# A transformer layer rewritten from token-major to feature-major, with its input resident on chip

**Profiler page.** The page is one execution under the profiler, slowest core; times in us unless marked ns, Lnnn a source line. Parts: engine busy times, 40 slices in busy tenths (PEclk is TensorE's granted clock), DMA queues, the critical chain, the costliest instruction groups (busy, mean ns, idle before and its releaser), DMA issues.

```text
span 1089.3 us, 13254 instructions; the slowest of 8 cores (1075.8 to 1089.3 us)
## 1 busy us (share of the span) xinstructions
PE 857.6 (79%) x4052; PEld 364.0 (33%) x4052; DVE 522.3 (48%) x745; ACT 487.0 (45%) x740; POOL 145.6 (13%) x272
## 2 busy tenths in 40 slices
PE   0144888776957578888888767799999899998988
PEld 0132333333522112222222224454444344443432
DVE  1032365646322323425243456536547756586568
ACT  3034556653114667888878633334430144302420
POOL 9400126100000000000000070301130130301000
PEclk9977989988987569999999978899999899999989
DMA  9995178711153000000000079321350431303004
GB/s 185 159 195 147 16 101 108 115 40 44 45 183 116 0 1 1 1 1 1 1 1 1 1 179 178 56 33 19 61 77 1 78 54 25 39 1 59 1 39 194
DMA packets 58178, 69.57 MB, mean 64 GB/s; under 512 B 8448, under 2 KB 48128, under 8 KB 57984
## 3 DMA queue, kind: packets, MB, share of 16 engines
q0 software_dynamic: 40896, 38.03, 24.3%
q1 hardware_dynamic: 17216, 30.70, 8.4%
HBM read 97.28 MB, written 9.44 MB: 98 GB/s over the span
## 4 chain that ended last, share of the span: by engine, by line
PE 62%; ACT 11%; DVE 10%; issue 7%; DMA 6%; POOL 2%; ACTq 0%; SPq 0%; DVEq 0%; POOLq 0%
PE ps_all L689 9%; PE ps_all L676 8%; PE ps_all L705 8%; PE ps_all L601 4%; PE ps_all L658 4%; PE ps_all L629 4%; PE ps_all L485 4%; DMA arena<-w_ada 3%; PE ps_all L632 3%; PE ps_all L631 3%; PE ps_all L630 3%; PE ps_all L440 2%; ACT arena L777 2%; PE ps_all L538 2%; ACT arena L869 2%
## 5 line engine op out<-in xcount | busy, mean ns | idle before, releaser
L869 ACT ACTIVATE arena<-ps_all 128x1024 bf16<-128x1024 f32 (+1 forms) x168 | 156.0, 961 | 18.4 <-PE ps_all L602 18.3
L689 PE MATMUL ps_all<-arena 128*128 128x512 bf16 x528 | 121.8, 389 | 8.0 <-DVE arena L1201 8.0
L705 PE MATMUL ps_all<-arena 128*128 128x512 bf16 x528 | 118.9, 385 | 4.9 <-DVE arena L1201 4.9
L937 ACT ACTIVATE arena<-arena 128x1536 f32<-128x1536 f32 x22 | 32.6, 1483 | 193.2 <-DVE arena L1195 193.2
L676 PE MATMUL ps_all<-arena 128*128 128x512 bf16 x528 | 118.5, 380 | 0.5 <-DVE arena L1147 0.5
L1246 POOL DMA_DIRECT2D arena<-w_gate x48 | 25.6, 589 | 571.8 <-DVE arena L1096 429.6
L485 PE MATMUL ps_all<-arena 128*128 128x512 bf16 x336 | 85.2, 404 | 1.0 <-ACT arena L755 1.0
L601 PE MATMUL ps_all<-arena 64*128 64x512 bf16 (+1 forms) x168 | 64.8, 387 | 19.0 <-ACT arena L854 11.7
L689 PEld LDWEIGHTS ps_all<-arena 128*128 128x128 bf16 x528 | 52.3, 100 | 74.5 <-issue 16.0
L440 PE MATMUL ps_all<-ident,arena 128*128 128x128 f32 x192 | 37.5, 346 | 50.1 <-DVE arena L994 29.4
L705 PEld LDWEIGHTS ps_all<-arena 128*128 128x128 bf16 x528 | 50.9, 99 | 72.5 <-issue 16.3
(11 more groups left out here) (126 smaller groups left out, 1263.5 us busy)
## 6 DMA issues: line engine op xcount, KB each, us to landing
arena<-w_ada POOLq DMA_DIRECT2D x96, 128.0 KB, 10.7
arena<-xin SPq DMA_DIRECT2D x24, 512.0 KB, 9.4
yout<-arena SPq DMA_DIRECT2D x12, 512.0 KB, 2.7
arena<-w_down POOLq DMA_DIRECT2D x22, 256.0 KB, 7.5
arena<-w_in POOLq DMA_DIRECT2D x40, 128.0 KB, 28.5
arena<-w_gate POOLq DMA_DIRECT2D x40, 128.0 KB, 5.1
arena<-w_up POOLq DMA_DIRECT2D x40, 128.0 KB, 5.3
arena<-c_dfts SPq DMA_DIRECT2D x8, 512.0 KB, 8.8
```

The source lines that it names most:

```text
L689: ins = h.matmul(bank(3 + b), wu_r[slot][:, k, fo:fo + 128], hT[:, k, b * 512:(b + 1) * 512], start=(k == 0), stop=(k == 7))
L705: ins = h.matmul(bank(6 + j % 2), uT[:, fl, i * 128:(i + 1) * 128], wd[:, fl, n * 512:(n + 1) * 512], start=(fl == 0), stop=(fl == nf - 1))
L869: h.activation(out=Eo, in_=ps_all[:, pr[0] * 512: pr[0] * 512 + 1024].rearrange("p (c n) -> p c n", c=2)[:, :, 0:nq], func=AF.Exp, scale=0 ...
```

**Starting point.**

- median of 3 runs: 1089.31 us (1088.28 to 1090.16)
- profiled execution, its own time: 1090.74 us
- span of its slowest core: 1089.3 us (cores 1075.8 to 1089.3)
- TensorE matmul busy: 857.6 us (79%), 4052 instructions
- VectorE, ScalarE busy: 522.3 us (48%), 487.0 us (45%)
- HBM read, written: 97.28 MB, 9.44 MB
- mean granted TensorE clock, slowest core: 0.917
- granted clock, 350 to 400 us: 0.50
- chain that ended last, by engine: PE 62%, ACT 11%, DVE 10%, issue 7%, DMA 6%, POOL 2%

**Reference program.**

```python
def trunk_layer(x, cond, lp, layer_idx, rope, k_ctx, v_ctx):
    shift1, scale1, gate1, shift2, scale2, gate2 = ada_modulation(cond, w_ada, b_ada)   # silu(cond) @ w_ada + b_ada
    h = rmsnorm(x, n1) * (1 + scale1) + shift1
    proj = h @ w_in                                   # 1024 -> 256 + 768 + 768 + 768
    xf, q, k, v = jnp.split(proj, [D_FOURIER, D_FOURIER + D_QK, D_FOURIER + 2 * D_QK], axis=-1)
    q = rmsnorm(q per head of 64, qg); k = rmsnorm(k per head of 64, kg)
    # sample tokens only: axial rope on q and k, 512 cached keys and values appended
    o = diff_attention(q, k_all, v_all, lam)          # softmax(q1 k1) v - lam * softmax(q2 k2) v, 6 heads
    o = rmsnorm(o, subg) * (1.0 - lam_init)
    mix = jnp.concatenate([fourier_mix(xf), o], axis=-1) @ w_out
    x = x + gate1 * mix
    h2 = rmsnorm(x, n2) * (1 + scale2) + shift2
    x = x + gate2 * conv_glu(h2, w_gate, w_up, conv_w, conv_b, w_down)
    return x, k, v                                    # k, v of the prompts are outputs too

def conv_glu(h, w_gate, w_up, conv_w, conv_b, w_down):   # 1024 -> 2816 -> 1024
    g = h @ w_gate
    gp = jnp.pad(g, ((0, 0), (1, 1), (0, 0)))
    g = gp[:, :-2] * conv_w[0] + gp[:, 1:-1] * conv_w[1] + gp[:, 2:] * conv_w[2] + conv_b
    return (jax.nn.silu(g) * (h @ w_up)) @ w_down
```

**Change tried.** The input arrives feature-major from the host and stays on chip in three blocks of 512 tokens; the residual is added in place and the same blocks are stored as the output. The sum of squares of a norm is a matmul with a matrix of ones. All six parts of the modulation are columns (one value per feature partition). The prompt keys and the cached keys go to and from HBM feature-major, so that the second key pass and all transposes are gone. The output and down projections are feature-major. The activations of all 22 chunks stay on chip, and the down projection is one pass at the end over all chunks. The convolution reads the gate result straight from PSUM, with two buffers behind it and banks that rotate over all 8. The weights are laid out in the order of use, so that one transfer reads a whole slot. The diff, cut to its core:

```diff
+    xT = din("xT", [128, 3, 8, 512])
...
+    w_ada = din("w_ada", [24, 128, 8, 256])
+    w_in = din("w_in", [5, 128, 8, 512])
+    w_out = din("w_out", [128, 8, D])
+    w_gate = din("w_gate", [NFC, 128, 8, 128])
+    w_up = din("w_up", [NFC, 128, 8, 128])
+    w_down = din("w_down", [8, 128, NFC, 128])
...
+        x = [carve(b * 16384, [128, 8, 512]) for b in range(3)]
+        hT = carve(49152, [128, 8, NTOK], BF16)
         mixT = hT
...
+        order = [(m, b) for b in range(3) for m in range(4)] + [(m, b) for m in range(4, 14) for b in range(3)]
+        order = [mb for mb in order if mb[0] < 2] + [mb for mb in order if mb[0] >= 2]
         units = []
-        for m in range(14):
-            for b in range(3):
-                units.append(("q", m, b, 3 * m + b))
-            if m == 3:
-                units.append(("ada_bc2",))
-            if m == 5:
-                units.append(("win3",))
-            if m == 6:
-                units.append(("ada_pp3",))
-            if m == 9:
-                units.append(("ada_pp4",))
-                units.append(("win4",))
-            if m == 11:
-                units.append(("cache_k",))
+        for u, (m, b) in enumerate(order):
+            units.append(("q", m, b, u))
+            if (m, b) in ((5, 2), (7, 2), (9, 2), (11, 2)):
+                units.append(("ada", 2 + (m - 5) // 2))
...
+            def ada_part(j, slots, landed, done, bk):
+                for qq in range(4):
+                    h.wait_ge(landed[qq], done)
+                    for c2 in range(2):
+                        c = 2 * qq + c2
+                        for k in range(8):
+                            ins = h.matmul(bank(bk, 2, 2 * c), slots[qq][:, k, c2 * 128:(c2 + 1) * 128], sT[:, k, :], start=(k == 0), stop=(k == 7))
+                    ins.then_inc(ada_mm, 1)
+            def sumsq1(b):
+                h.wait_ge(sq1_ok, 2 * b + 2)
                 for k in range(8):
...
+                    ins = h.matmul(bank(b), ones_bf, sq1[:, k, :], start=(k == 0), stop=(k == 7))
+                ins.then_inc(ss1_mm, 1)
             h.wait_ge(d_cbf, 16)
+            h.wait_ge(s_pre, 3)
+            sumsq1(0)
+            ada_part(1, wa0[0:4], d_wa0[0:4], 16, 6)
+            ada_part(0, wa0[4:8], d_wa0[4:8], 16, 7)
+            sumsq1(1)
+            sumsq1(2)
...
+                    if u < 6:
+                        h.wait_ge(h_d, 5 * b + 5)
+                        h.wait_ge(h_a, 3 * b + 3)
+                        h.wait_ge(ln1_ok, min(3, u + 1))
...
-            h.wait_ge(d_win[2], 128)
-            h.wait_ge(d_win[0], 256)
-            for ti in range(4):
-                i = 8 + ti
-                B6, B7 = (6, 7) if ti % 2 == 0 else (3, 4)
-                if ti == 0:
-                    h.wait_ge(ck_ev, 6)
-                if ti == 1:
-                    h.wait_ge(ln_ok, 36)
-                if ti >= 2:
-                    h.wait_ge(kst_ev, ti - 1)
-                for k in range(8):
-                    h.matmul(bank(B6), hT[:, k, i * 128:(i + 1) * 128], win_slots[2][:, k, :], start=(k == 0), stop=(k == 7))
-                for k in range(8):
-                    ins = h.matmul(bank(B7, 256), hT[:, k, i * 128:(i + 1) * 128], win_slots[0][:, k, 0:256], start=(k == 0), stop=(k == 7))
-                ins.then_inc(kt_mm, 1)
...
+            def sumsq2(j):
+                h.wait_ge(sq2_ok, j + 1)
+                if j % 8 == 0 and j >= 16:
+                    h.wait_ge(ln2_ok, j // 8 - 1)
+                h.matmul(bank(4 + (j // 8) % 2), ones_bf, sq2[j % 3], start=(j % 8 == 0), stop=(j % 8 == 7)).then_inc(ss2_mm, 1)
             h.wait_ge(f_ok, 24)
             h.wait_ge(f_ln, 24)
             h.wait_ge(e_ok, NA)
...
+            h.wait_ge(d_wout, 16)
+            for j in range(24):
+                b, m = j // 8, j % 8
+                if j >= 4:
+                    h.wait_ge(x1_ok, j - 3)
+                for k in range(8):
+                    ins = h.matmul(bank(j % 4), wout[:, k, m * 128:(m + 1) * 128], mixT[:, k, b * 512:(b + 1) * 512],
+                                   start=(k == 0), stop=(k == 7))
+                ins.then_inc(op_mm, 1)
+                if j >= 2:
+                    sumsq2(j - 2)
+            sumsq2(22)
+            sumsq2(23)
...
             def gate_block(f, b):
...
+                h.wait_ge(d_gu[f % NGU], 32 * (f // NGU + 1))
                 if f == 0:
...
+                    h.wait_ge(h2_d, 4 * b + 4)
+                    h.wait_ge(h2_a, 4 * b + 4)
+                    h.wait_ge(x1_ok, 24)
+                    h.wait_ge(ln2_ok, 3 if b == 2 else 1)
                 else:
...
+                    h.wait_ge(cv_ok, 4 * f)
+                    if b < 2 and f >= 2:
+                        h.wait_ge(uT_ok, 3 * (f - 2) + b + 2)
                 for k in range(8):
...
+                    ins = h.matmul(bank(ffn_bank(f, b)), wg_r[f % NGU][:, k, :], hT[:, k, b * 512:(b + 1) * 512], start=(k == 0), stop=(k == 7))
                 ins.then_inc(g_mm, 1)
             def up_block(f, b):
...
                 if f == 0:
...
+                    h.wait_ge(ln2_ok, 2 if b < 2 else 3)
+                elif b == 2:
+                    h.wait_ge(uT_ok, 3 * (f - 1) + 1)
                 for k in range(8):
...
+                    ins = h.matmul(bank(ffn_bank(f, 3 + b)), wu_r[f % NGU][:, k, :], hT[:, k, b * 512:(b + 1) * 512], start=(k == 0), stop=(k == 7))
                 ins.then_inc(u_mm, 1)
...
             gate_block(0, 0)
...
             gate_block(0, 1)
...
+            h.wait_ge(ln2_ok, 3)
+            up_block(0, 0)
+            up_block(0, 1)
             gate_block(0, 2)
...
+            up_block(0, 2)
             for f in range(1, NFC):
                 for b in range(3):
                     gate_block(f, b)
                 for b in range(3):
                     up_block(f, b)
...
+            for j in range(24):
+                d_, b = j // 3, j % 3
+                h.wait_ge(d_wd[d_], 16)
+                if j == 0:
+                    h.wait_ge(cv_ok, 4 * NFC)
+                if j >= 8:
+                    h.wait_ge(y_ok, j - 7)
+                for f in range(NFC):
+                    if j < 3 and f == NFC - 2:
+                        h.wait_ge(uT_ok, 3 * (NFC - 2) + b + 1)
+                    if j < 3 and f == NFC - 1:
+                        h.wait_ge(uT_ok, 3 * (NFC - 1) + b + 1)
+                    ins = h.matmul(bank(down_bank(j)), wd[d_][:, f, :], uT[:, f, b * 512:(b + 1) * 512], start=(f == 0), stop=(f == NFC - 1))
+                ins.then_inc(dn_mm, 1)
...
+            def rstd_of(b):
+                h.wait_ge(ss1_mm, b + 1)
+                h.activation(out=rstd1[b], in_=bank(b), func=AF.Ln, scale=1.0 / D, bias=epsc[:]).then_inc(ln1_ok, 1)
+                h.wait_ge(ln1_ok, b + 1)
+                h.activation(out=rstd1[b], in_=rstd1[b], func=AF.Exp, scale=-0.5).then_inc(rs1_ok, 1)
+            def h_odd(b):
                 cnd = 0 if b < 2 else 1
...
+                h.wait_ge(xn_ok, b + 1)
+                if b == 0:
+                    h.wait_ge(s_G, 1)
+                    h.wait_ge(ada_ev, 2)
+                for k in range(5, 8):
+                    h.activation(out=hT[:, k, b * 512:(b + 1) * 512], in_=xn[b][:, k, :], func=AF.Identity,
+                                 scale=G1[:, k, cnd:cnd + 1], bias=mods[:, 0, k, cnd:cnd + 1]).then_inc(h_a, 1)
             for b in range(3):
...
+                h.wait_ge(d_x[b], 16)
+                if b > 0:
+                    h.wait_ge(ss1_mm, b)
+                for hf in range(2):
+                    h.activation(out=sq1[:, 4 * hf:4 * hf + 4, :], in_=x[b][:, 4 * hf:4 * hf + 4, :], func=AF.Square).then_inc(sq1_ok, 1)
+                rstd_of(b)
+                if b == 0:
+                    h.wait_ge(s_pre, 5)
+                    h.activation(out=lam_t[:, 2:4], in_=lam_t[:, 0:2], func=AF.Exp).then_inc(s_cexp, 1)
+                h_odd(b)
...
+                t1 = t1f[f % 2]
+                g0 = ffn_bank(f, 0)
+                h.wait_ge(g_mm, 3 * f + 2)
+                if f >= 2:
+                    h.wait_ge(uT_ok, 3 * (f - 1))
+                h.activation(out=t1[:, 0:1024], in_=ps_all[:, g0 * 512:g0 * 512 + 1024], func=AF.Identity, scale=w1, bias=cb).then_inc(t1_a, 1)
+                h.wait_ge(g_mm, 3 * f + 3)
+                h.activation(out=t1[:, 1024:1536], in_=bank(ffn_bank(f, 2)), func=AF.Identity, scale=w1, bias=cb).then_inc(t1_a, 1)
+                h.wait_ge(cv_ok, 4 * f + 4)
+                h.activation(out=t1, in_=t1, func=AF.Silu).then_inc(si_ok, 1)
...
+            def xn_of(b):
+                h.wait_ge(rs1_ok, b + 1)
+                h.tensor_tensor(out=xn[b], in0=x[b], in1=rstd1[b].unsqueeze(1).to_broadcast([128, 8, 512]), op=ALU.mult).then_inc(xn_ok, 1)
+            def h_even(b):
                 cnd = 0 if b < 2 else 1
...
+                h.wait_ge(xn_ok, b + 1)
+                for k in range(5):
```

(181 more changed lines are left out.)

601 lines of the change are left out of this document (131 added, 470 removed).

**Outcome.** New time over old: 0.9086, so faster.

The changed kernel took 989.7 us (988.14 to 990.24) against 1088.8 us of the kernel before on the same chip: a ratio of 0.9086, 95% interval 0.907 to 0.9102, or 99 us less. The forecast was 977 us, within 945 to 1008 us. Some executions of any of these kernels are slower, with one die at a lower granted clock; all times and ratios here leave those out.

The account below looks back on a forecast made before the run. TensorE's order of work was taken to bound the kernel in four changed stretches, with attention unchanged. Savings of 30, 33, 30 and about 19 us summed to 112 us, giving 977 us, within 945 to 1008 us.

Parts of the forecast that it names:

- the key pass, the cached-key transposes and the replicated modulation matmuls together: Between start and attention: dropping the token-major prompt-key pass, these transposes and matmuls, less new casts, saves 33 us.
- two of three restarts: Down projection at the end: one pass instead of three avoids two restarts of TensorE, about 19 us less.
- The danger that I named for a slower result: Channel mixer: convolution (4.1 to 4.5 us) outlasts the 5.2 us up block, TensorE's clock halves, about 1190 us; slower 0.02.
- 30 us for the start: Start to first projection matmul, 106 us before: without per-tile transposes the normalised input comes 30 us sooner.
- 30 for the output projection and second norm: Output projection to second chunk's up projection, 104 us before: without transposes, 30 us less.
- The normalised input at 75 to 80 us: Start: after the modulation weights only column sums and three rounds of roughly 16 us each precede the projection.
- my three terms: Output projection to second chunk's up projection: 48 us of matmuls, 13 us of last norm, 10 us of first chunks.

**Why the prediction was right.**

**The main cause.** TensorE's own path got shorter in four stretches where it had done extra passes or waited for other engines: 25.7 us at the start, 30.8 us in the projection with the key pass, 26.5 us from the output projection to the second norm, 23.0 us in the channel mixer; 4.5 us came back in the Fourier mix, and the attention (297.7 and 297.0 us) stayed. The sum is 102 us between the profiled spans, 99 us by the medians. Separate runs show 17 us of it for the key pass and 18 us for the down passes; the rest is read from the two traces. It isn't the form of the transfers alone: the kernel before with nothing but weights laid out for one transfer per slot took 1093.8 us, 1.0026 of the time before.

**The key pass was on the path.** I expected 33 us from the key pass, the cached-key transposes and the replicated modulation matmuls together; the stretch fell by 30.8 us. Without the key pass alone the kernel before fell to 0.9845 of its time, 16.9 us. The remaining 14 us were not tried one by one.

**One down pass.** I expected 19 us from two of three restarts; the stretch fell by 23.0 us. With three passes put back into the changed kernel and resident activations, buffers and convolution kept, it took 0.9249 of the time before instead of 0.9086: 18 us. The evictions of a pass stood ahead of the convolution of the chunk in flight, so TensorE waited 4.9 us behind each of the first two passes, ran the next 24 matmuls in 8.15 and 6.8 us instead of 5.18, and waited 3.6 us for the last chunk ahead of the last pass. With one pass the first 20 chunks are multiplied while the last is still being activated.

**The convolution from PSUM just fitted.** The danger that I named for a slower result was that each gate block, which waits for the convolution of the chunk before, would stand still. The gate and up blocks ran back to back, 5.18 us for most groups of 24 matmuls and at most 5.34, from 657.33 to 870.18 us, with a granted clock of 1.00. It was as close as I had said: the convolution took 3.8 us, and from the third chunk on the gate blocks began 0.25 to 0.34 us behind its end, where the second chunk's gate block, which did wait for it, began 0.15 us behind.

**Where the forecast was too low by 13 us.** The mechanism held; terms were mis-sized, most of them too hopefully. I had 30 us for the start, 33 for the projection with the key pass, 30 for the output projection and second norm, 19 for the down passes and nothing for the rest: 112 us. The profiled spans fell by 25.7, 30.8, 26.5 and 23.0 us, with 4.5 us back in the Fourier mix and 0.7 us gained in the attention. So 14.5 us of optimism was set off in part by 4.0 us more from the down passes and 0.7 us in the attention, which is luck. The other 3 us lie between the profiled executions and the medians.
- "The normalised input at 75 to 80 us": the last block came at 83.3 us. The kernel asks for the second block of the input only when six of eight weight pieces are there; it landed at 51.6 us, 17 us after it was issued. TensorE, idle from 43.9 to 55.6 us, then ran the sums of squares at half clock, 3.57 us for 8 matmuls instead of 1.73.
- The output projection and second norm: my three terms, 48 us of matmuls, 13 us of last norm and 10 us of first chunks, make 71 us, which is 33 us less than 104 and not the 30 that I put into the sum. All three came longer: 49.4 us to the last output projection matmul (629.2 us), 15.6 us from there to the first chunk's third gate block (644.84 us), and 12.5 us more to the second chunk's up blocks. In the 15.6 us VectorE and ScalarE first finished the norm of the block before, which stands between the last evictions, so that the last sum of squares came at 633.1 us. Then they handed the 8 pieces of the last block to and fro through two buffers from 636.0 to 644.5 us, some 1.86 us for two pieces.
- The Fourier mix, which I had counted as unchanged, got 4.5 us longer. The cached values, loaded early before, now load beside the position table that TensorE waits for; the table took 20.44 us. With the cached values held back until it had landed, it took 14.75 us and the kernel 986.29 us, 0.9032 of the time before instead of 0.9086.

**The start is explained only in part.** I first held the refilling of six input slots for most of the 25.7 us. With 12 slots and nothing to refill, the kernel before became slower (1.0086), since the modulation weights then landed at 66.8 instead of 51.3 us. With 12 slots and the weights ahead of most tiles, the load order of the changed kernel, it gained nothing clear (0.9979, 0.9952 to 1.0006); its projection began 8 us earlier on the slowest core and 5 us earlier by the median core. The merged transfers alone gave nothing either (1.0026). That points to the feature-major norm for most of the gain, but it isn't shown: order and merged transfers were each tried alone, and the changed kernel has both. By the two traces, at about 51 us either kernel has the weights and some input; the old one still has three blocks to transpose one after another and only then projects, the new one has its first block done, two blocks of about 16 us left, and 24 of the first 64 projection matmuls already run before the last block is ready. No run put back the token-major norm into the changed kernel.

**The second norm was not taken apart.** No run divides its 26.5 us. In the old chain of that stretch (104 us) the transposes are 12.7%, the statistics about 11% and the replicated modulation matmuls 6.6%, some 32 us that the new chain doesn't have; the sums of squares in it are 5.3% of 77.5 us, some 4 us. The difference is close to the gain, but it is a reading of two chains, not a test.

**What to carry to other kernels.**

Cut the span at the same marks in both traces and price the stretches one by one; a term that looks unchanged (here a table load) can still grow by a load that moved beside it. A chain shows only what was waited for, so the last instruction of a kind is looked up in the timeline. Work that another engine must do between two TensorE phases was cheapest here with only one such boundary: one down pass instead of three was worth 18 us with identical matmuls. Removing one visible wait, as with the refilled slots, isn't yet a gain when the bytes behind it only come at another time.

**What was not expected of the hardware.**

With the weights of the kernel before merged into larger transfers, weights and input changed places: the same modulation weights were there at 38.8 instead of 51.4 us, while ScalarE got the first input tile at 39.5 instead of 15.3 us, and the whole was 0.3% slower. Larger packets and an earlier issue may both have done it.

The changed kernel's start ran TensorE at half its clock (1.2 of 2.4 GHz). The window of 45 to 60 us after (us, then busy time of each engine with its instructions, granted clock, DMA share, GB/s):

```profile
45.00:60.00 15.00, 3.57 (x8) 1.02 (x8) 1.70 (x4) 5.86 (x6) 0.00 (x0) 0.50 1.00 254
```

The Trainium skill, "TensorE: Matmul & The Clock Gate", Part 1, names these two levels; the trace agrees with 3.57 and 1.73 us for 8 matmuls of 512 columns.

The kernel before did the same. Its rows give 1.00 for these 15 us, but its trace has no clock record ahead of 64.4 us, and the duration of 8 transposes tells the level:

```profile
57.95 1.94 PE L440 MATMUL ps_all<-ident,arena 128*128 128x128 f32 x8 [0.21 <-DVE arena L987]
...
79.50 1.94 PE L440 MATMUL ps_all<-ident,arena 128*128 128x128 f32 x8 [0.21 <-DVE arena L987]
...
83.35 1.39 PE L440 MATMUL ps_all<-ident,arena 128*128 128x128 f32 x8 [0.26 <-DVE arena L987]
```

At 79.50 us the record says 0.50 and at 83.35 us 1.00; those at 57.95 us took as long as at half clock. From 74 to 106 us the mean granted clock was 0.67.
